# One-hot products list the slots of the experts, and rows move by index between a dense copy and their token's place

### What does this kernel compute?

```python
def hier_moe(x, w_group, b_group, w_router, b_router, w_gate_up, w_down):
    ...
    top_v, top_i = lax.top_k(e_in_group, TOP_K_IN_GROUP)             # TOP_K_IN_GROUP = 2
    weights = g_w * jax.nn.softmax(top_v, axis=-1)
    expert = (g_idx[:, None] * EXPERTS_PER_GROUP + top_i).reshape(-1).astype(jnp.int32)
    ...
    xp = jnp.zeros((n_blocks * MOE_BLOCK, d), x.dtype).at[dest].set(xf[tok_sorted])
    ...
    def expert_block(a):
        xb, e = a
        gate, up = jnp.split(xb @ w_gate_up[e], 2, axis=-1)          # d = 1024, F_EXPERT = 512
        return (jax.nn.silu(gate) * up) @ w_down[e]
    ...
    y = jax.ops.segment_sum(yp[dest] * w_sorted[:, None].astype(x.dtype), tok_sorted, num_segments=n)
```

### Which lines change?

`x_rows` and its first filling go. Each layer has two new DRAM tensors: `h_rows`, a dense copy of the token rows, and `y_rows`, with two places for each token, one for each of its experts. Products of one-hot matrices on TensorE list, for every slot, the token whose row it holds (or a number out of bounds, NOROW, for an empty slot). GpSimd then gathers the rows of each pair of experts from `h_rows` by these lists and scatters each expert's result rows to their token's place in `y_rows`; numbers out of bounds are skipped in both. At the end, five dense loads fetch the results of all tokens. The rank of a token within its expert is permuted over the 64 partitions, and the lists of the further passes come from a second set of products.

```diff
-    c[:, C_ROW:C_ROW + E] = CAP * turn
-    c[:, C_FAR:C_FAR + E] = E * CAP - CAP - CAP * turn
-    c[:, C_PASS:C_PASS + NB - 1] = CAP + XC * np.arange(NB - 1)
+    c[:, C_RANK:C_RANK + CAP] = sum((np.arange(CAP) >> b & 1) << n for n, b in enumerate((3, 4, 2, 5, 1, 0)))
+    code = np.stack([tok + T, tok, tok], 1)
+    c[:, C_CODE:C_CODE + 3 * NT] = (code - NOROW).reshape(P, -1)
+    c[:, C_BLK:C_BLK + XTRA + 1] = XC * np.arange(XTRA + 1) + 1
+    c[:, C_BASE] = 2 * NOROW + p // CAP
+    c[:, C_BASE + 1] = 4 * NOROW + p // XC
...
-        idx = sb("idx", [P, 2, NT], I32)
+        rowt = sb("rowt", [P, PAIRS + E + 2 * (XTRA + NB) + 6], I32)
+        x_row, y_row, now = rowt[:, 0:PAIRS], rowt[:, PAIRS:PAIRS + E], rowt[:, PAIRS + E:PAIRS + E + 6]
+        y_row2 = rowt[:, PAIRS + E + 6:PAIRS + E + 6 + XTRA + NB]
+        x_row2 = rowt[0:XC, PAIRS + E + 6 + XTRA + NB:PAIRS + E + 6 + 2 * (XTRA + NB)]
...
-        x_dram = nc.dram_tensor("x_rows", (XR, D), F32).ap()
+        h_dram = [nc.dram_tensor(f"h_rows{l}", (T, D), F32).ap() for l in range(2)]
+        spare = nc.dram_tensor("spare", (2, 16), F32).ap()
+        y_dram = [nc.dram_tensor(f"y_rows{l}", (4 * T, 512), F32).ap() for l in range(2)]
...
-        def store_rows(eng, at, y, done_sem, parts=2):
-
-            r, n = P // parts, D // parts
-            for z in range(parts):
-                eng.dma_start(x_dram[at, n * z:n * z + n], y[r * z:r * z + r, :]).then_inc(done_sem, 16)
+            return tflat[0:r, D * (2 - k):D * (3 - k)]
+
+        def y_both(i):
+            at, r = 2 * i, rows(i)
+            v = (hflat[:, D * at:D * at + 2 * D] if i < 2 else
+                 W[:, D * (at - 4):D * (at - 4) + 2 * D] if i < LS else tflat[:, D:3 * D])
+            return v[0:r].rearrange("p (k d) -> p k d", k=2)
...
-                def rows_in(p, j):
-                    sp.wait_ge(M["xt_mm"], pdone(l, p - 2))
-                    sp.dma_start(xg[:, j, :], x_dram[bass.ds(P * p, P), :]).then_inc(x_in[j], 16)
-
-                def step(n, j, e, pair=None):
...
-                layer_wait(sp, l, "disp", 32 * NT)
-                rows_in(0, 0)
                 if l:
+                    layer_wait(sp, 1, "tr2", 2 * LS + 1)
+                    layer_wait(sp, 1, "disp", 16 * NT)
                     part(EG, 1, 1)
...
+                layer_wait(pe, l, "route_ok", 2)
+                for c in range(2 * NT):
+                    for z in range(P // CAP):
+                        x = mm(ps[CAP * z:CAP * z + CAP, 7, 0:2 * E], w_at(R2_A, 2 * NT, CAP)[:, c, :],
+                               w_at(R2_B, 2 * NT, 2 * E)[:, c, :], start=(c == 0), stop=(c == 2 * NT - 1))
+                x.then_inc(L["route_mm"], 1)
...
                 meet(pe, k0)
+                layer_wait(pe, l, "route_ok", 3)
+                for c in range(2 * NT):
+                    for z in range(P // XC):
+                        x = mm(ps[XC * z:XC * z + XC, 4, 0:2 * XTRA], w_at(R2_A2, 2 * NT, XC)[:, c, :],
+                               w_at(R2_B2, 2 * NT, 2 * XTRA)[:, c, :], start=(c == 0), stop=(c == 2 * NT - 1))
+                x.then_inc(L["route_mm"], 1)
...
-            act.dma_start(x_dram.rearrange("(n p) d -> p n d", p=P), X[:, 0:1, :].to_broadcast([P, XR // P, D])).then_inc(
-                S["rows_set"], 16)
...
-                    act.wait_ge(M["y_ok"], done(l, n))
-                    carry(act)
-                    store_rows(act, bass.ds(CAP * n, CAP), yh[:, j, :], y_out[j])
...
+            def y_loads(l):
+                for j in range(2):
+                    act.wait_ge(y_out[j], 16 * PAIRS * (l + 1) + 16)
+                act.wait_ge(S["y_last"], l + 1)
+                rows2 = y_dram[l].rearrange("(k t z) c -> t k (z c)", k=2, z=2)
+                for i in in_turn:
+                    act.dma_start(y_both(i), rows2[toks(i)]).then_inc(y_in[i], 16)
...
+                layer_wait(dve, l, "disp", 16 * NT)
+                hots = hot.rearrange("p k i e -> p (k i) e")
+                codes = [C[:, C_CODE + NT * x:C_CODE + NT * (x + 2)] for x in range(2)]
+                pick = w_at(R2_B, 2 * NT, 2, E)
+                for x in range(2):
+                    link(tt(pick[:, :, x, :], hots, b3(codes[x], E), ALU.mult))
+
+                layer_wait(dve, l, "route_mm", 1)
+                link(tt(mh, hot, bank(6, NT, E).unsqueeze(1).to_broadcast([P, 2, NT, E]), ALU.mult))
+                link(v.tensor_reduce(at_rank, mh.rearrange("p k i e -> p (k i) e"), AX, ALU.add))
+                tt(w_at(R2_A, 2 * NT, CAP), C[:, C_RANK:C_RANK + CAP].unsqueeze(1).to_broadcast([P, 2 * NT, CAP]),
+                   b3(at_rank, CAP), ALU.is_equal).then_inc(L["route_ok"], 1)
...
-                v.tensor_copy(idx[:, :, :].rearrange("p k i -> p (k i)"), st[:, 24:24 + 2 * NT]).then_inc(L["idx_ok"], 1)
+                layer_wait(dve, l, "route_mm", 2)
+                link(ts(y_row[:, :], ps[:, 7, 0:E], 2.0, C[:, C_BASE:C_BASE + 1], ALU.mult, ALU.add))
+                for z in range(2):
+                    x = ts(x_row[CAP * z:CAP * z + CAP, :], ps[CAP * z:CAP * z + CAP, 7, E + z:2 * E:2], float(NOROW),
+                           None, ALU.add)
+                    if z:
+                        x.then_inc(L["rows_ok"], 1)
                 link(ts(tab[l][:, 0, :], ex[0:1, 16:48], 1.0, None, ALU.add))
                 link(tt(late[:, 0:1], late[:, 0:1], pa[:, 47:48], ALU.add))
-                v.tensor_copy(tab[l][:, 1, :], bef[0:1, :]).then_inc(L["bounds"], 1)
+                link(v.tensor_copy(tab[l][:, 1, :], bef[0:1, :]))
+                link(ts(first, bef, float(XC), float(1 - CAP), ALU.mult, ALU.add))
+                link(tt(t1, bank(6, NT, E), first.unsqueeze(1).to_broadcast([P, NT, E]), ALU.add))
+                link(stt(out=t1, in0=bank(6, NT, E), scalar=float(CAP), in1=t1, op0=ALU.is_ge, op1=ALU.mult))
+                link(tt(mh, hot, t1.unsqueeze(1).to_broadcast([P, 2, NT, E]), ALU.mult))
+                link(v.tensor_reduce(at_slot, mh.rearrange("p k i e -> p (k i) e"), AX, ALU.add))
+                over, only = w_at(R2_G, 2 * NT, XTRA + 1), w_at(R2_B2, 2 * NT, 2, XTRA)
+                at_row = w_at(R2_M, 2 * NT)
+                link(tt(over, b3(at_slot, XTRA + 1), C[:, C_BLK:C_BLK + XTRA + 1].unsqueeze(1).to_broadcast(
+                    [P, 2 * NT, XTRA + 1]), ALU.is_ge))
+                link(v.tensor_reduce(at_row, over, AX, ALU.add))
+                link(stt(out=at_row, in0=at_row, scalar=float(-XC), in1=at_slot, op0=ALU.mult, op1=ALU.add))
+                link(ts(at_row, at_row, float(XC - 1), None, ALU.add))
+                link(tt(over[:, :, 0:XTRA], over[:, :, 0:XTRA], over[:, :, 1:XTRA + 1], ALU.subtract))
+                for x in range(2):
+                    link(tt(only[:, :, x, :], over[:, :, 0:XTRA], b3(codes[x], XTRA), ALU.mult))
+                tt(w_at(R2_A2, 2 * NT, XC), C[:, C_I32:C_I32 + XC].unsqueeze(1).to_broadcast([P, 2 * NT, XC]),
+                   b3(at_row, XC), ALU.is_equal).then_inc(L["route_ok"], 1)
...
+                layer_wait(dve, l, "route_mm", 3)
+                v.memset(y_row2[:, 0:1], NOROW * 4)
+                ts(y_row2[:, 1:XTRA + 1], ps[:, 4, 0:XTRA], 4.0, C[:, C_BASE + 1:C_BASE + 2], ALU.mult, ALU.add)
+                ts(x_row2[:, 0:XTRA], ps[0:XC, 4, XTRA:2 * XTRA], float(NOROW), None, ALU.add).then_inc(L["rows_ok"], 1)
...
-                layer_wait(pool, l, "h_ok", NT)
-                layer_wait(pool, l, "idx_ok", 1)
-                for i in range(NT):
-                    for k in range(2):
-                        g.indirect_dma_start(out=x_dram, out_offset=bass.IndirectOffsetOnAxis(
-                            ap=idx[0:rows(i), k, i:i + 1], axis=0), in_=h_row(l, i), in_offset=None,
-                            bounds_check=XR - 1, oob_is_err=False).then_inc(L["disp"], 16)
-                layer_wait(pool, l, "disp", 32 * NT)
-                layer_wait(pool, l, "bounds", 1)
+                layer_wait(pool, l, "wo_mul", 2 * NT)
+                layer_wait(pool, l, "wo_add", 2 * NT)
+                g.memset(w(W_XG, 2 * D), 0.0).then_inc(S["xg_set"], 1)
+                for j, i in enumerate(norm_turn):
+                    layer_wait(pool, l, "h_ok", j + 1)
+                    pool.dma_start(h_dram[l][toks(i), :], h_row(l, i)).then_inc(L["disp"], 16)
+                layer_wait(pool, l, "disp", 16 * NT)
+                layer_wait(pool, l, "rows_ok", 1)
+
+                def at_rows(ap):
+                    return bass.IndirectOffsetOnAxis(ap=ap, axis=0)
+
+                def rows_in(p, lane):
+                    pool.wait_ge(M["xt_mm"], pdone(l, p - 2))
+                    carry(pool)
+                    g.tensor_copy(now[:, lane:lane + 1], x_row[:, bass.ds(p, 1)]).then_inc(S["x_now"], 1)
+                    pool.wait_ge(S["x_now"], p + (PAIRS * l + 1))
+                    carry(pool)
+                    g.indirect_dma_start(out=xg[:, lane, :], out_offset=None, in_=h_dram[l],
```

(159 more changed lines are left out.)

17 lines of the change are left out of this document (7 added, 10 removed).

### What does the profiler show before the change?

The page is one execution under the profiler, slowest core; times in us unless marked ns, Lnnn a source line. Parts: engine busy times, 40 slices in busy tenths (PEclk is TensorE's granted clock), DMA queues, the critical chain, the costliest instruction groups (busy, mean ns, idle before and its releaser), DMA issues.

```text
span 2128.1 us, 25379 instructions
## 1 busy us (share of the span) xinstructions
PE 1681.8 (79%) x8325; PEld 776.7 (36%) x8326; DVE 485.5 (23%) x1022; ACT 337.1 (16%) x665; POOL 120.6 (6%) x147
## 2 busy tenths in 40 slices
PE   5988778688966788888977569999758897877782
PEld 2433333345442443333332234444423333332331
DVE  1679344321140101000000142122401100000003
ACT  3022244222110011101110120001111011111011
POOL 0012000121110000000000100001110000000001
PEclk8999888798977999999999879999879999999997
DMA  9951596687027597999999940200478999999995
GB/s 353 416 182 71 181 335 237 210 267 287 1 113 310 218 407 298 420 420 423 421 423 422 363 160 0 79 0 2 198 285 344 365 416 420 424 423 421 423 421 197
DMA packets 144963, 604.27 MB, mean 284 GB/s; under 512 B 15951, under 2 KB 18288, under 8 KB 128361
## 3 DMA queue, kind: packets, MB, share of 16 engines
q1 hardware_dynamic: 113648, 522.55, 61.8%
q10 hardware_dynamic: 21025, 46.17, 5.7%
q0 software_dynamic: 10208, 34.48, 4.5%
HBM read 551.57 MB, written 52.01 MB: 284 GB/s over the span
## 4 chain that ended last, share of the span: by engine, by line
PE 59%; DMA 18%; DVE 10%; issue 7%; ACT 3%; SPq 1%; POOL 1%; ACTq 0%; DVEq 0%; POOLq 0%
PE ps L921 17%; PE ps L934 9%; PE ps L1046 8%; DMA ring<-in_w_down_dram 8%; DMA ring<-in_w_gate_up_dram 5%; PE ps L588 5%; PE ps L659 3%; PE ps L688 2%; PE ps L965 2%; DVE W L1537 1%; PE ps L977 1%; PE ps L783 1%; DMA ring<-in_w_ada_dram 1%; PE ps L533 1%; PE ps L509 1%
## 5 line engine op out<-in xcount | busy, mean ns | idle before, releaser
L921 PE MATMUL ps<-ring,W 128*64 128x512 f32 x2048 | 480.7, 618 | 70.8 <-issue 41.9
L921 PEld LDWEIGHTS ps<-ring,W 128*64 128x64 f32 x2048 | 178.6, 142 | 361.8 <-issue 360.1
L934 PE MATMUL ps<-ring,W 128*64 128x512 f32 x1024 | 237.2, 604 | 53.2 <-DVE W L1860 41.5
L1071 ACT ACTIVATE W<-ps 128x512 f32<-128x512 f32 (+3 forms) x244 | 138.1, 579 | 802.5 <-PE ps L934 339.6
L1854 DVE TENSOR_TENSOR W<-W,ps 128x256 f32<-128x256 f32 x64 | 27.0, 421 | 783.4 <-ACT W L1388 783.4
L1046 PE MATMUL ps<-hT,ring 128*128 128x512 f32 x384 | 168.0, 597 | 0.0
L934 PEld LDWEIGHTS ps<-ring,W 128*64 128x64 f32 x1024 | 81.9, 138 | 167.4 <-issue 167.4
L1046 PEld LDWEIGHTS ps<-hT,ring 128*128 128x128 f32 x384 | 72.8, 191 | 94.5 <-issue 94.5
L688 PE MATMUL ps<-ring,hT 128*128 128x512 f32 x192 | 88.7, 618 | 1.9 <-DVE W L1552 1.9
L1537 DVE SCALAR_TENSOR_TENSOR W<-W,prm 128x512 f32<-128x512 f32 x116 | 85.2, 802 | 0.0
L943 PE MATMUL ps<-C,W 128*128 128x128 f32 x256 | 46.6, 308 | 40.5 <-DMA W<-x_rows 40.5
(11 more groups left out here) (311 smaller groups left out, 1384.5 us busy)
## 6 DMA issues: line engine op xcount, KB each, us to landing
ring<-in_w_gate_up_dram SPq DMA_DIRECT2D x128, 2048.0 KB, 18.0
ring<-in_w_down_dram SPq DMA_DIRECT2D x64, 2048.0 KB, 18.8
ring<-in_w_ada_dram SPq DMA_DIRECT2D x24, 2048.0 KB, 9.1
x_rows<-X ACTq DMA_DIRECT2D x1, 18944.0 KB, 70.9
ring<-in_cache_k_dram SPq DMA_DIRECT2D x64, 256.0 KB, 3.2
W<-x_rows SPq DMA_DIRECT2D x32, 512.0 KB, 17.1
x_rows<-W ACTq DMA_DIRECT2D x128, 128.0 KB, 6.9
ring<-in_cache_v_dram POOLq DMA_DIRECT2D x48, 256.0 KB, 5.3
```

Of the source, the lines that this page charges most:

```text
L921: x = mm(ps[CAP * z:CAP * z + CAP, 2 + j, :], xt[:, k, :], at[:, :, 256 * z:256 * z + 256], start=(k == 0), stop=(k == KD - 1))
L934: x = mm(ps[CAP * z:CAP * z + CAP, 5 + j, :], ht[:, k % 2, CAP * (k // 2):CAP * (k // 2) + CAP], ring[:, 3 * j + 2, at:at + 512], start=(k ...
L1071: return fn(out, src, ACT.Copy, **k)
```

### How fast was the old version?

| what | value |
|---|---|
| timed runs, us | 2129.11, 2130.87, 2131.98 (median 2130.87) |
| span of the profiled execution, us | 2128.1 |
| TensorE busy (matmuls), us | 1681.8, 79% of the span |
| VectorE, ScalarE, GpSimd busy, us | 485.5, 337.1, 120.6 |
| mean DMA rate over the span, GB/s | 284 |
| MB read from, written to HBM | 551.57, 52.01 |
| chain that ended last | TensorE 59%, DMA 18%, VectorE 10% |
| experts of layer 0, layer 1 (first product to last store issued), us | 654 to 1204, 1568 to 2095 |
| further passes, both layers (loads of their rows) | 14 |
| gathers by index at a layer's end: count, us each on GpSimd | 10, 1.0 |
| first filling of `x_rows`, us from issue to landing | 70.9 |

### What did the forecast say?

DMA was taken to set the pace over most of both expert stages. Gains of 26 (row bytes), 6 (ahead of experts) and 6 (ends) made 38 us, less 4 for GpSimd's handling: 2097 us, range 2072 to 2126.

### Did it help?

New time over old: 0.9891, so faster.

The changed kernel takes 2110.79 us (median of 5 runs, 2099.4 to 2112.06) where the kernel before takes 2130.87 us (5 runs beside them). The ratio is 0.9891 with a 95% interval from 0.9857 to 0.9924, so it is faster by 0.8% to 1.4%. The profiled execution has a span of 2097.5 us and is the fastest of the five.

The account below looks back on a forecast made before the run.

Parts of the forecast that it names:

- the bytes of empty slots: Both expert stages, DMA-paced windows of 642 us: rows are 7.7% of traffic, half skipped; 25 us, perhaps 27, saved.
- a window of layer 0 in which TensorE had little slack: Expert-stage window from 869 us: time the DMA gains there was still counted as saved, through the 131 us after it.
- a lead in the ring: Weight loads getting ahead in the window from 869 us, kept for the next 131 us, where TensorE's share is 76%.
- the 4 us taken off for GpSimd's handling: Deduction from the summed gain of 38 us for GpSimd's added handling.
- The stretches ahead of the experts: Before the first expert: ten scatters go, VectorE operations and TensorE products are added; 3 us saved in each layer.
- The end: End of each layer: ten gathers of 1 us become five plain loads behind one more scatter; 3 us saved each.
- The first filling: Filling of the old tensor goes, in a stretch the chain of waits gives to other work: nothing gained.
- The rival: Each of 14 further passes waits some 5 us, skipped rows cost full DMA time: 2189 us; chance of slower 0.11.

### Why the prediction held within its range, and which steps were off

The forecast was 2097 us within 2072 to 2126, faster; measured were 2110.8 us. The direction held, and the gain was 20 us where 34 had been summed.

**The main cause is the bytes of empty slots, as forecast.** With the changed kernel made to move empty slots again, and all else kept but for a few small VectorE operations per layer, the whole gain went: 2135.3 us against 2105.8 us for the unchanged one on the same chip, 23 us by the ratios to the kernel before, uncertain by some 11 us. Where DMA is saturated a pair of experts took 32.3 us with all slots moved, 31.1 us with empty ones skipped, and 30.0 us with no rows at all. The forecast counted 25 to 27 us for this.

**Not every saturated window paid.** The forecast let saved bytes count wherever the DMA engines were full, also in a window of layer 0 in which TensorE had little slack, whose gain was to pass as a lead in the ring to the stretch behind it. In layer 0 the time from the first product to the last further pass was 345.2 us before and 345.1 us after (342.3 us in the second trace), so skipping brought little or nothing there although the DMA engines were full. The gain came behind it, 5.4 us from that pass to the loads of the results, 213.8 us before and 208.4 us after (208.5 us in the second trace). TensorE's waits for the ring, over both layers, fell from 47.8 us only to 31.0 us.

**The step that failed is the 4 us taken off for GpSimd's handling.** The rest of the change cost the expert stages more than that: with all slots moved they took 1103.4 us, where the kernel before took 1090.9 us with the same 32.3 us per pair, so 12.5 us more, all of it in layer 1 and for each a single trace. The timed runs agree with that size: with all slots moved the kernel was 3 us slower than the kernel before, by the ratios, though its stretches around the experts, from the first routing on, were 11.6 us shorter. What repeats from trace to trace is the end of layer 1. The stretch from its last further pass to the loads of the results took 105.1 us in the kernel before (107.1 us with half of its rows left out), and 110.7 to 113.6 us in all six traces of the changed kernel and its variants. With no rows moved in layer 1 it was still 110.7 us, so the bytes of the rows are not what costs there. It shows at layer 1's last six experts, where DMA no longer binds. Windows over these (us; PE, PEld, DVE, ACT, POOL busy; granted clock; DMA share; GB/s), of the kernel after and then of the one before:

```profile
1975.00:2066.00 91.00, 73.90 (x316) 28.08 (x316) 6.29 (x14) 8.10 (x19) 6.04 (x11) 0.94 0.77 316
```

```profile
2010.00:2095.00 85.00, 70.90 (x316) 28.01 (x316) 6.27 (x14) 8.30 (x20) 0.00 (x0) 0.98 0.88 363
```

The stretch is 6.0 us longer. The same 316 matmuls are busy 3.0 us longer at a clock of 0.94 in place of 0.98, and the idle time without a releaser is 7.8 us in place of 5.4: among it two gaps of 2.83 and 3.34 us, where the kernel before has one of 3.36 us. What holds TensorE's instructions back in those gaps the traces don't show, and it wasn't tried; it stays open, and so does whether GpSimd's work has a part in it. Besides, in layer 0 the rows of further passes came late in three places, by 2.4 us in all, now that one engine issues them in one order with the other rows. So the expert stages became about 9 us shorter over three traces of the kernel after (two as it is and one with the first filling added, 1082.1 us in the mean against 1090.9 us), not 22 us shorter.

**The stretches ahead of the experts gave more than counted,** 10.2 us in the profiled execution (37.9 to 31.1 us and 37.8 to 34.5 us) where 6 had been taken. The scatters and the wait for rows went, and the added products keep TensorE at work until the first expert: the first 32 expert products took 7.1 us in both layers at a granted clock of 1.00, where they had taken 9.1 and 9.7 us at 0.77 and 0.75 after 20 us of waiting. At 1.00 they take what they take later in the stage. The Trainium skill's page "TensorE: Matmul & The Clock Gate", section "Part 1: The HAM clock gate", has the array at 1.2 GHz after idling and at 2.4 GHz once it has been busy; the granted clocks agree. (The time of these 32 products counts to the expert stages, not to the 10.2 us.) In layer 1 the stretch lost 3.3 us to the dense copy of the rows, whose last part landed 18 us after its issue, with weights in flight beside it.

**The end gave less than the 6 us counted**: 2.4 us at the very end, 0.9 us between the layers. Where the rest went was not followed. **The first filling was free,** as forecast: written again, it left the time as it was (2106.6 against 2105.8 us).

So the sum came out some 14 us too high: chiefly by the handling, and a little by the bytes and the end, with 4 us given back by the stretches ahead. These sizes carry the spread of single traces.

**The rival did not come.** The forecast's way to a slower kernel had skipped rows cost DMA time like full ones and each further pass wait 5 us. Skipped rows were seen to cost little: with every row of layer 1 skipped a pair took 30.0 us in place of 32.3. The passes waited 2.4 us in all.

### What carries over to other kernels?

Where weights stream at the full DMA rate, count every other byte in the queue: skipping the half of the row traffic that was padding was worth 1.2 us in 32.3 per pair of experts, but only where the consumer really waited for the stream. That the profile shows the DMA engines full does not tell that; look at the consumer's waits for the stream as well, 47.8 us here, of which the change took 16.8 us. Fewer bytes need not pay: half of the rows, all of them on 64 of the 128 partitions, saved nothing.

### What did the runs show of the hardware?

A gather or scatter whose numbers are all out of bounds is issued and lands, and costs the stream little: with all of layer 1's lists out of bounds a pair of experts took 30.0 us, 2.2 us less than with all rows moved, where the rows' 1.05 MB at 420 GB/s come to 2.5 us. With loads of 64 rows into partitions 0 to 63 in place of 128 rows into all, the rate of the whole core fell to about 233 GB/s for one slice of 3.3 us per pair, and a pair took 32.8 us, no less than the 32.3 us with all rows. Idle time of TensorE without a releaser, ahead of an expert's products, came to 39.5 to 49.4 us in every trace, most of it in gaps of 2.0 to 4.4 us, often behind a further pass or at one of the last experts. Such gaps cost twice, since the matmuls behind them often run at the lower clock: behind one of 3.34 us, 32 products of an expert took 8.78 us at a granted clock of 0.81, in place of 7.07 us.
